# A hybrid decoder trunk on one core: matmul blocks, bank orders and the first expert pair rearranged

## The diff under test

In `USES`, `yT2` and `yT3` swap banks and `off_1` comes ahead of `hi` in bank 1. TensorE does `scores(1)` behind the `lv8` products and the compressed values instead of ahead of them, the `off` products ahead of `hi` and `values(3)`, and the second block of memory values ahead of `scores(6)`. ScalarE drains `off` ahead of `hi`. VectorE masks `lv8` ahead of `normalise(0)`, and does the three steps on `hg` behind `keep_pT(3)`. In the expert part the two pairs that were written out ahead of TensorE's loop are gone and the loop starts at 0; with them goes the order in which pair 0 gathered its second half only behind its first gate/up rows.

```diff
--- before.py
+++ after.py
@@ -43,9 +43,9 @@
 NG = len(GROUPS)
 USES = {
     0: ["xT1", "dg_0", "lv1_0", "lv2_0", "lv4_0", "lv8_0", "cc", "lv16_0", "lv32_0", "ch", "lv64_0", "off_0",
-        "wo0", "wo2", "yT0", "cq0", "yT3", "co0", "co2", "zT2"],
-    1: ["xT2", "dg_1", "lv1_1", "lv2_1", "lv4_1", "cb", "lv8_1", "lv16_1", "hg", "lv32_1", "lv64_1", "hi", "off_1",
-        "wo1", "wo3", "yT1", "yT2", "cq1", "co1", "co3", "zT3", "pos"],
+        "wo0", "wo2", "yT0", "cq0", "yT2", "co0", "co2", "zT2"],
+    1: ["xT2", "dg_1", "lv1_1", "lv2_1", "lv4_1", "cb", "lv8_1", "lv16_1", "hg", "lv32_1", "lv64_1", "off_1", "hi",
+        "wo1", "wo3", "yT1", "yT3", "cq1", "co1", "co3", "zT3", "pos"],
     2: ["xT3", "rsrow", "cmph", "vwgl", "cmp_s_0"] + [f"s{n}_0" for n in range(NN)] + ["av"]
        + [f"s{n}_0" for n in range(NN, NG)],
     3: ["xT0", "hf", "ksvs", "cmpo", "cmp_s_1"] + [f"s{n}_1" for n in range(NG)],
@@ -800,7 +800,6 @@
                 for tt in range(2):
                     ins = pe.transpose(bk[:, tt * P:(tt + 1) * P], cmpP[:, tt * P:(tt + 1) * P], ident)
                 bank_done(ins, "cmp_t")
-                scores(1)
                 half_level(8)
                 settled("cmp_t")
                 bank_free(pe, l, "o6")
@@ -811,6 +810,7 @@
                        i % 2 == 0, False)
 
 
+                scores(1)
                 turn_probs(0)
                 two_T("cc", u6, 256, xnT)
                 values(0)
@@ -830,9 +830,6 @@
                 scores(4)
                 turn_probs(3)
 
-                two_N("hi", dense[:, 1, 2048:4096].rearrange("p (k c) -> p k c", k=8), 0, 256, xnT)
-                values(3)
-
                 wait("qt128")
                 wait("kt128")
                 bks = [bank_free(pe, l, f"off_{half}") for half in range(2)]
@@ -842,12 +839,15 @@
                         ins = mm(bks[half][:, c * P:(c + 1) * P], kt[1][ch, c, 0:P], qt[1][ch, c, P:256], True, True)
                         if c == 1:
                             bank_done(ins, f"off_{half}")
+                two_N("hi", dense[:, 1, 2048:4096].rearrange("p (k c) -> p k c", k=8), 0, 256, xnT)
+                values(3)
+
                 scores(5)
                 turn_probs(4)
 
 
                 values(4)
-                settled("off_0", "off_1", "hi")
+                settled("off_0", "hi")
                 bk = bank_free(pe, l, "av")
                 for hd in range(4):
                     e = slice(hd * HD, (hd + 1) * HD)
@@ -926,9 +926,9 @@
                 unit_loaded(pe, l, 11)
                 cross_query(0)
                 turn("y", "cross", 1)
+                bank_done(memory_values(1), "memv")
                 settled("cq0")
                 scores(NN)
-                bank_done(memory_values(1), "memv")
                 cross_query(1)
                 turn_probs(NN)
                 settled("cq1", "memv")
@@ -995,20 +995,18 @@
                 wait("xhat0_ffn")
                 wait("xhat1_ffn")
                 gather(0, 0)
+                gather(0, 1)
                 wait("npass_ready")
                 alone(pe)
                 npass = pe.value_load(npass_i[0:1, 0:1], min_val=1, max_val=MAXP)
-                def pair(t, odd, slot_of, first=False):
+                def pair(t, odd, slot_of):
 
                     it = t
 
                     for b in range(2):
-                        if not first:
-                            pe.wait_ge(edrained[b], t + 2)
+                        pe.wait_ge(edrained[b], t + 2)
                         pe.wait_ge(edrained[2 + b], it * 2 + 1)
                     for half in range(2):
-                        if first:
-                            pe.wait_ge(edrained[half], 2)
                         for e in range(2):
                             expert_loaded(pe, l, t, odd, half * 2 + e)
                         for k in range(4 * half, 4 * half + 4):
@@ -1019,8 +1017,6 @@
                                     ins = mm(banks[2][at:at + SLOTS, 0:512], xg[:, k, e * SLOTS:(e + 1) * SLOTS], w,
                                              k == 0, k == 7)
                         ins.then_inc(small_read if half == 0 else efilled[2], 1)
-                        if first and half == 0:
-                            gather(0, 1)
                         for k in range(4 * half, 4 * half + 4):
                             for q in range(4):
                                 w = slot_of(half * 2)[:, (k % 4) * 1024 + q * 256:(k % 4) * 1024 + (q + 1) * 256]
@@ -1079,9 +1075,7 @@
                             mm(banks[b][:, 0:512], pgT[:, tt * P:(tt + 1) * P], ys[:, n * 512:(n + 1) * 512],
                                True, True).then_inc(efilled[b], 1)
 
-                pair(0, False, eslot, True)
-                pair(1, True, odd_of(l))
-                with pe.Fori(1, npass * (PAIRS // 2)) as i:
+                with pe.Fori(0, npass * (PAIRS // 2)) as i:
                     pair(i * 2, False, eslot)
                     pair(i * 2 + 1, True, odd_of(l))
                 n_pairs = npass * PAIRS
@@ -1230,11 +1224,11 @@
                 bank_drained(drain("ch", [(cvh_b, whole, 1.0)]), "ch")
                 exps(4)
                 keep_pT(3)
-                bank_drained(drain("hi", [(hi_b, whole, 1.0)]), "hi")
                 for half in range(2):
                     use = f"off_{half}"
                     ao = A_[2].rearrange("p (c h) t -> p c h t", h=2)[:, :, half, :]
                     bank_drained(drain(use, [(ao, lambda b: two(b[:, 0:256]), 1.0)]), use)
+                bank_drained(drain("hi", [(hi_b, whole, 1.0)]), "hi")
                 exps(5)
                 keep_pT(4)
                 bk = bank_full(act, l, "av")
@@ -1686,10 +1680,10 @@
                 link(ins)
                 V.tensor_tensor(cp, cp, bc(crr.unsqueeze(2), 16, NCMP), MUL).then_inc(ev("cmp_p"), 1)
 
+                level_mask("lv8", 4)
+                level_q(32)
                 normalise(0)
                 maxima(1)
-                level_mask("lv8", 4)
-                level_q(32)
                 keep_pT(0)
                 normalise(1)
                 level_mask("lv16", 5)
@@ -1704,15 +1698,14 @@
                 level_q(128)
                 keep_pT(2)
                 normalise(3)
+                level_mask("lv64", 7)
+                maxima(4)
+                keep_pT(3)
 
                 wait_drained(dve, l, "hg")
                 link(V.tensor_scalar(hgs_b, hgs_b, 1.0, None, ADD))
                 link(V.reciprocal(hgs_b, hgs_b))
                 link(V.tensor_tensor(hgs_b, hgs_b, hgr_b, MUL))
-                level_mask("lv64", 7)
-                maxima(4)
-                keep_pT(3)
-
                 normalise(4)
                 maxima(5)
                 keep_pT(4)
```

## The program it belongs to

```python
for l in range(DEPTH):                                   # DEPTH = 2
    xn = rmsnorm(h, norm_mix[l])
    (q, kc, vc, ksl, vsl, kwn, vwn, gl, cb, cc, ch,
     hq, hf, hi, hg) = split(xn @ w_in[l])               # 3096 columns
    o_nsa  = nsa_attention(...)      # compressed, selected and window branch, 8 heads, gated
    o_conv = short_conv(cb, cc, ch, conv_w[l])
    o_hgrn = hgrn2(hq, hf, hi, hg, ...)                  # 4 heads, chunkwise gated recurrence
    h = h + concat([o_nsa, o_conv, o_hgrn]) @ w_out[l]
    h = h + cross_attention(rmsnorm(h, norm_cross[l]), rmsnorm(mem, norm_mem[l]),
                            cross_wq[l], cross_wkv[l], cross_wo[l])   # 4 heads, 256 memory tokens
    h = h + hier_moe(rmsnorm(h, norm_ffn[l]), ...)       # 32 experts, top 1 group, top 2 experts
return rmsnorm(h, norm_final)

def hier_moe(xn, ...):
    # gate and up: (1024 x 1024), down: (512 x 1024) for each of 32 experts
    ys = ragged_dot(silu(g_) * u_, w_dn, sizes) * gate
    return zeros_like(xf).at[tok_s].add(ys)
```

## The kernel as it stood

| | |
|---|---|
| time, median of 3 runs (lowest to highest) | 1371.01 us (1368.61 to 1373.49) |
| time of the profiled execution, and its span | 1368.61 us, 1366.5 us |
| busy: TensorE matmul, VectorE, ScalarE, GpSimd | 1226.0, 487.5, 246.5, 77.5 us |
| HBM read | 453.53 MB, 333 GB/s over the span |
| chain that ended last: TensorE, DMA, VectorE | 60%, 31%, 4% |
| DMA share of 235 to 240 us, of 250 to 260 us, of 280 to 300 us | 0.05, 1.01, 1.01 |
| granted TensorE clock of 235 to 240 us, of 250 to 260 us | 0.50, 1.00 of full speed |

### One profiled run, no edit

How to read it: one execution, slowest core, us unless ns; L and a number is a source line. 1 busy time by engine, 2 the same in 40 slices (tenths; PEclk the granted TensorE clock), 3 DMA queues, 4 the chain that set the end, 5 groups by cost and what they waited for, 6 DMA issues and landing times.

```text
span 1366.5 us, 26030 instructions
## 1 busy us (share of the span) xinstructions
PE 1226.0 (90%) x10688; PEld 722.7 (53%) x10688; DVE 487.5 (36%) x1096; ACT 246.5 (18%) x573; POOL 77.5 (6%) x104
## 2 busy tenths in 40 slices
PE   7999997998888898899899999979989899898986
PEld 6978665453443443444488885645434444353442
DVE  4276326422322232222252663353322223232323
ACT  3022223111111111111120222221111111111111
POOL 0221200100000000000031230000000000000000
PEclk9999998999999999999999999989999999998998
DMA  8331348899999999999944113789999999999993
GB/s 360 114 140 62 123 183 371 340 426 426 428 430 427 429 428 428 427 429 429 419 178 153 47 63 123 319 343 427 426 428 429 429 429 428 428 428 429 428 429 147
DMA packets 33275, 455.40 MB, mean 333 GB/s; under 512 B 3776, under 2 KB 4160, under 8 KB 5312
## 3 DMA queue, kind: packets, MB, share of 16 engines
q1 hardware_dynamic: 33216, 454.59, 79.2%
HBM read 453.53 MB, written 1.05 MB: 333 GB/s over the span
## 4 chain that ended last, share of the span: by engine, by line
PE 60%; DMA 31%; DVE 4%; ACT 1%; issue 1%; SPq 1%; DVEq 0%; ACTq 0%
PE bank L515 58%; DMA share<-in_w_dn 14%; DMA share<-in_w_gu 14%; DMA streams<-in_w_gu 3%; PE bank L745 1%; DVE rest L1888 1%; SPq L391 1%; PE bank L574 1%; DMA share<-in_mem 0%; PE bank L1044 0%; DVE small L1594 0%; DVE h L1510 0%; ACT streams L1203 0%; ACT ring L1203 0%; ACT rest L1203 0%
## 5 line engine op out<-in xcount | busy, mean ns | idle before, releaser
L515 PE MATMUL bank<-share,rest 128*32 128x512 f32 (+1 forms) x2432 | 281.2, 537 | 25.8 <-DMA share<-in_w_dn 25.8
L515 PE MATMUL bank<-dense,rest 128*32 128x256 f32 (+2 forms) x1824 | 187.2, 478 | 12.7 <-DMA share<-in_w_gu 6.9
L515 PE MATMUL bank<-ring,rest 128*32 128x256 f32 (+1 forms) x1792 | 181.3, 490 | 19.1 <-DMA share<-in_w_gu 17.3
L515 PEld LDWEIGHTS bank<-share,rest 128*32 128x32 f32 x2432 | 91.3, 115 | 132.7 <-issue 93.8
L515 PE MATMUL bank<-streams,dense 128*128 128x256 f32 (+2 forms) x928 | 152.8, 339 | 1.8 <-ACT streams L1134 1.8
L515 PE MATMUL bank<-rest 96*128 96x512 f32 (+1 forms) x288 | 122.0, 579 | 34.4 <-DVE rest L1888 34.4
L515 PE MATMUL bank<-rest,xhat 128*128 128x96 f32 x1088 | 141.1, 284 | 2.6 <-DVE rest L1797 2.6
L515 PEld LDWEIGHTS bank<-streams,dense 128*128 128x128 f32 (+1 forms) x928 | 132.9, 177 | 17.8 <-issue 3.5
L515 PEld LDWEIGHTS bank<-rest,xhat 128*128 128x128 f32 x1088 | 129.8, 196 | 19.7 <-issue 16.7
L515 PEld LDWEIGHTS bank<-dense,rest 128*32 128x32 f32 (+1 forms) x1824 | 70.2, 112 | 130.7 <-issue 100.8
L515 PEld LDWEIGHTS bank<-ring,rest 128*32 128x32 f32 x1792 | 65.7, 113 | 135.6 <-issue 98.9
(11 more groups left out here) (238 smaller groups left out, 989.3 us busy)
## 6 DMA issues: line engine op xcount, KB each, us to landing
share<-in_w_dn SPq DMA_DIRECT2D x64, 2048.0 KB, 18.8
ring<-in_w_gu SPq DMA_DIRECT2D x48, 2048.0 KB, 20.8
dense<-in_w_gu SPq DMA_DIRECT2D x48, 2048.0 KB, 24.1
share<-in_w_gu SPq DMA_DIRECT2D x24, 2048.0 KB, 22.8
dense<-in_w_units SPq DMA_DIRECT2D x18, 2048.0 KB, 9.1
streams<-in_w_gu SPq DMA_DIRECT2D x8, 2048.0 KB, 27.0
dense<-in_w_units SPq DMA_DIRECT2D x4, 1024.0 KB, 5.9
dense<-in_w_units SPq DMA_DIRECT2D x2, 1184.0 KB, 5.4
```

The costliest lines, as they stand in the source:

```text
L515: return pe.matmul(out_ap, lhsT=lhsT, rhs=rhs, start=start, stop=stop, skip_group_check=True)
```

## Expected

DMA's unbroken weight stream bounds the expert stage, so delays before pair 0's first release count per layer: 3.4 + 1.1 + 1.2 + 1.7 = 7.4 us, 14.8 in all, plus 1 to 2 for the clock: 1386.5 us, range 1379 to 1394.

## On the chip

Change in run time: +1.5%.

| | before | after |
|---|---|---|
| time, median (lowest to highest), 4 runs each | 1370.53 us (1368.61 to 1373.49) | 1392.38 us (1387.20 to 1393.35) |
| ratio after to before, 95% interval | | 1.015 (1.0118 to 1.0181) |
| span of the profiled execution | 1366.5 us | 1387.8 us |

The kernel is 1.5% slower: 21.9 us between the medians, 21.3 us between the spans of the two profiled executions, which took 1368.61 and 1389.85 us. TensorE has the same 10688 matmuls, and every engine nearly the same busy time (TensorE 1228.5 instead of 1226.0 us), so the time is in waits, with a part in the clock.

A forecast was written before the change was run, and what follows sets the result against it.

The forecast's parts named there:

- the strongest way to the other side: The `hi` gap is absorbed by the later 3.05 us wait and the clock hides the gather: about 1366 us; faster 0.04.
- Everything ahead of the first weight load of the expert stage counts in full: Every microsecond TensorE's path gains or loses before pair 0's first release counts once per layer.
- The wait ahead of `hi`: Attention stage: TensorE idles from about 138.1 to 141.5 us until ScalarE drains the `off` banks, +3.4 us per layer.
- The clock: TensorE's clock may fall in the new gap ahead of `hi`: 1 to 2 us in all.
- The rival: The `hi` gap is absorbed because the later 3.05 us wait for the probabilities shrinks by as much; no separate chance.
- `scores(1)` and the mask: Attention stage: normalise(0) waits behind the lv8 mask and level_q(32), so turn_probs(0) comes about 1.1 us later per layer.
- Cross-attention: yT2 waits for cq0's drain and scores(6) stands behind memory values; its exponentials start later, +1.2 us per layer.
- First pair: Expert stage: the gather's second half, 3.7 us at the low clock, makes the first release about 1.7 us later.
- The loop in place of the two pairs written out: Expert stage: the loop replacing the written-out pairs costs nothing, because TensorE waits for DMA there soon.

## Review

### Why the prediction was right, and which terms were mis-sized

The change makes the kernel 1.5% slower, 1392.38 against 1370.53 us, and over half of that comes from one move: the block `hi` now stands in bank 1 behind `off_1`, whose drain ScalarE does only behind the exponentials of group 4 and a copy. TensorE waits 3.4 us for it in each layer and then runs `hi` at a lower clock, 1.7 us longer. With this move alone the kernel took 1384.09 us against 1370.57 us (+0.95%), with TensorE idle 3.56 us ahead of `hi` in each layer; with the same move and ScalarE draining `off` ahead of those exponentials, 1375.40 us, and an idle time of 0.71 us. The forecast was 1386.5 us in a range of 1379 to 1394: the direction and the main cause were right, the sum came out 6 us short. Its own terms (7.4 us per layer and 1 to 2 us for the clock) on the median of 1371.01 us give 1386.8 to 1387.8 us, a slip that changes little. It named as the strongest way to the other side about 1366 us, with the wait ahead of `hi` absorbed and the gather hidden. That doesn't follow from its terms either: without those two, 1.1 and 1.2 us per layer remain, which is 4.6 us slower and not 5 us faster.

**Everything ahead of the first weight load of the expert stage counts in full.** Right. The delay at the first load of layer 1 was 23.15 us and at the last wait for weights 22.9 us; in between DMA streams without a break (a DMA share of 1.01 from 1000 to 1300 us before the change, and from 1000 to 1320 us behind it) and has nothing in which to take a delay up.

**The wait ahead of `hi`, forecast 3.4 us.** Right to the row: 3.42 and 3.41 us in the two layers, with `hi` starting at 144.17 us in layer 0, behind the two drains. VectorE and ScalarE finished the steps of group 4 in the order that was read from the trace before, and the later wait of 3.05 us for the probabilities stayed as it was (3.04 to 3.05 us), because that chain (scores of group 5, maxima, exponentials, copy) starts behind `hi` and moves with it. The rival, that this wait would shrink by as much, fell. The Trainium skill, in "TensorE: Matmul & The Clock Gate" under "Architectural detail: the array is 16× 32×32, not 1× 128×128", calls ScalarE and VectorE "strict FIFO"; by that rule a drain that is ready waits for whatever stands ahead of it, and this trace agrees: `off` was ready at 140.75 us and drained from 143.44 us.

**The clock, forecast 1 to 2 us in all.** This term was mis-sized, and it was worked out from no row; it is the first step that failed. Behind the idle 3.42 us the granted clock over `hi` was 0.81 of full speed, so part of it ran at 1.2 instead of 2.4 GHz, in both layers and in the run with only that move too: 8.86 instead of 7.17 us, 1.7 us each time, 3.4 us in all. That it follows from the idle time was shown by giving TensorE seven products in the gap that nobody reads: the idle time fell to 0.74 us, the clock over `hi` was 1.00, the block took 7.17 us. With the drains of `off` moved ahead of the exponentials it was the same, 0.71 us idle and 7.17 us. With the seven products the kernel took 1382.10 us (ratio 1.0081, 1.0059 to 1.0104), only 2.0 us below that with the gap empty, within the intervals; the size of the saving on the whole kernel is therefore not settled, that on the block is. The Trainium skill, in the same page under "Part 1: The HAM clock gate", says that TensorE's clock has these two states and falls with idleness. By that rule `hi` loses time behind a long wait and not behind a short one, and these traces agree: 0.81 behind 3.42 us, 1.00 behind 0.74 us.

**The stretch behind it.** The output projection ended another 1.05 us later in layer 0 and 3.31 us later in layer 1. The forecast had nothing for this. It is the clock behind the old wait of 3.05 us. From that wait to the end of the output projection TensorE needed 37.0 to 38.6 us in fifteen of the sixteen layers profiled (two layers each of eight kernels), and 33.7 us once, in layer 1 of the profiled execution before. Both 37.0 and 38.6 us are found with `hi` moved and with `hi` in its old place. With only the expert part changed, whose code in that stretch is the same as before, it took 37.0 us. So up to 3.3 us of the 21.3 us difference of the two profiled spans is chance of that execution. How much of the stretch belongs to the change isn't settled. The trace before already had a price for a gap of this size: the same stretch took 37.0 us in layer 0 and 33.7 us in layer 1.

**`scores(1)` and the mask, forecast 1.1 us per layer, measured 1.8.** `turn_probs(0)` does wait for `normalise(0)` behind the mask, as forecast (0.97 us idle). Missed was that `lv8`, with `scores(1)` no longer ahead of it, reaches bank 1 before ScalarE has drained `cb` from it: 0.56 us idle, and the mask and `normalise(0)` come later by as much. `scores(1)` had covered that drain.

**Cross-attention, forecast 1.2 us per layer, measured 1.1 and 1.2.** Right: `yT2` waits 0.56 us for the drain of `cq0`, and the scores stand behind 3.6 us of memory values. The moves of `scores(1)` and the mask together with those in cross-attention, without the rest, made the kernel 1378.01 us against 1371.09 us, ratio 1.0055 (1.0036 to 1.0075).

**First pair, forecast 1.7 us per layer, measured -0.2 to +0.6.** This is the second step that failed. The forecast let the second half of the gather run at the low clock like the first (3.7 us). But gathering both halves without a pause, TensorE got its full clock during the second half: both together took 5.51 and 5.79 us in the two layers of the full change and 6.28 and 6.15 us with only this part changed, instead of 7.4 us, and the granted clock from 243 to 249 us was 0.66 and not 0.50. Before, a pause of 0.87 us lay between the first half and the first products, and those still ran mostly at the low clock (5.68 us). After the change the clock over the first products was 1.00 and they took about 3.6 us (an estimate, from their start to the first load, less the 0.8 us that this load came behind them before), which the forecast had right. What the gather costs ahead of the first load is given back by products at the full clock. With this part alone the kernel took 1372.33 us against 1370.57 us (ratio 1.0006, 0.9992 to 1.0020). The loop in place of the two pairs written out is in that run too and cost nothing that can be measured, as forecast.

The errors partly cancelled: 3.4 us too much for the first pair stood against about 1.4 us too little for `scores(1)`, 2 us for the clock over `hi`, and what the output projection added. With nothing for the first pair the forecast would have been about 1383 us, 9 us short, so that it came within 6 us is partly luck. The move of `hi`, the two dense moves and the expert part, each without the others, give +0.95%, +0.55% and +0.06%, together 1.56% against 1.50% for the whole. No further cause is needed for the total, though the intervals would leave room for one of a few microseconds. The move of the three steps on `hg` was never measured by itself; the traces put it at about 0.3 us per layer saved.

### What to carry to other kernels

Before moving a block to another place in a bank's order, look at who drains the block now ahead of it, and at everything that stands ahead of that drain in the same engine's program; here two drains that take 0.7 us together held TensorE for 3.4 us because exponentials came first. Work that seems movable often covers a drain (`scores(1)` covered that of `cb`), so its new and its old place both need a look. In front of a stream that DMA bounds, charge every delay in full. Count a gap of some 3 us on TensorE twice, by its length and by the clock behind it, and take the price of the second from a gap of that size in the trace before; the gaps of 0.7 us here cost only their length.

### What the runs showed of the hardware

- An idle time of 3.41 to 3.56 us on TensorE was followed by a granted clock of 0.81 over the next 8.8 us in all four places seen (two layers each of the full change and of the kernel with only `hi` moved). Behind 0.71 to 0.74 us the same block ran at 1.00, in 7.17 us, in all six places (the kernels with seven and with thirteen products in the gap, and the one with `off` drained early).
- A wait of 3.05 us was followed by a lower clock nearly every time: over the 13.5 us behind it the granted clock was 0.62 to 0.75 in fifteen of sixteen places, and 1.00 in one. That one is layer 1 of the kernel before, where the window of 827 to 840 us shows 1.00; the same code in the kernel with only the expert part changed shows 0.74. This is worth 3.3 us in that layer (33.7 against 37.0 us to the end of the output projection) between executions of the same code. The Trainium skill, in "TensorE: Matmul & The Clock Gate" under "Part 1: The HAM clock gate", says that the point at which the clock changes varies from run to run; these two executions agree.

```profile
827.00:840.00 13.00, 12.75 (x84) 8.55 (x85) 6.41 (x19) 2.40 (x6) 0.00 (x0) 1.00 0.39 163
```

```profile
827.00:840.00 13.00, 12.29 (x59) 9.45 (x60) 6.14 (x19) 2.13 (x6) 0.00 (x0) 0.74 0.42 178
```

The first line is the kernel before, the second the one with only the expert part changed.
